# Sample-group attention recorded as a generator and interleaved with the feed-forward groups of prompt tile 1

## The chip, the cores and the metric

The kernel runs on the 8 cores of one Trainium2 chip, the same program on each with its own share of the data: 2048 of 16384 prompt positions (with 128 positions of halo ahead) and 16 of 128 samples. No data passes between cores. The metric is device time in microseconds of the slowest core. The engines of a core are TensorE (PE, with PEld for its weight loads), VectorE (DVE), ScalarE (ACT), GpSimd (POOL) and SyncE (SP); each runs its own list of instructions in order, and they wait for each other by semaphores.

## What is computed

One layer of a decoder trunk, for a prompt and for a group of samples of one token each:

```
h  = rmsnorm(x)
p  = h @ w_in  -> [q (8x64) | k (2x64) | v (2x64) | conv GLU a (512) | conv GLU b (512)]
attention: each query reads itself and the previous 128 positions, sinks, relative bias
conv: GLU -> causal depthwise conv (width 31) -> LayerNorm -> swish
x  = x + concat(attn, conv) @ w_out
x  = x + relu(rmsnorm(x) @ w_up)^2 @ w_down
y  = rmsnorm_final(x)
```

A sample's keys and values are the 128 cached positions and its own. The samples' convolution, feed-forward and norms are the same functions with other state.

## The kernel before

The program is recorded in Python as a list of operations, each with an engine, the buffers that it reads and writes, and (for a DMA) the queue. The order on each engine is the order of recording; `Sched` adds the semaphore waits from the buffers. A wait is left out between operations of one engine that stand more than three places apart (`_skip`).

The startup loads constants and weights, casts `w_up` and `w_down` to bf16 in device memory (`wup_s`, `wdn_s`; 32 loads on POOL's queue), projects the halo and the 16 samples, and does the samples' convolution. Then comes the sample stage, and then eight tiles of 256 positions.

The sample stage goes through its 16 samples one at a time. `samp_A(s)` loads the cache of sample s into `kvff` (two buffers; three or five DMAs on SP's queue), casts it on POOL into `kvfr` (three buffers), transposes the keys on TensorE, copies them to `kTs` on VectorE, and calls `attn_A`, which does four head pairs: score matmuls (L447), bias addition out of PSUM on VectorE into `Ssbx` (L450), maximum (L458) and its negative (L463). `attn_B` then takes the four head pairs again: two exponentials on ScalarE (L488), four transposes of the probabilities on TensorE (L500), a copy out of PSUM on ScalarE (L504), four matmuls with the values (L531) that add up over all samples. `samp_A(s+1)` is recorded ahead of `samp_B(s)`. After the last sample come the normalisation, the output projection (L611), the second norm, and the transposes into `actT1`, whose last columns wait there for tile 7.

A tile has an A-phase (`aphase`, a generator with some 68 steps: norm, projections, attention of two blocks, convolution by diagonal matrices `diag`, output projection, second norm) and a feed-forward stage of 16 groups. A group is `emit_U` (16 matmuls with `w_up`, L972, relu on ScalarE, square on VectorE into `hidr`) and `emit_D` (8 matmuls with `w_down`, L1004, into four PSUM banks held for the tile). U of a group is recorded ahead of D of the group before it. Between the groups of tile t the A-phase of tile t+1 is recorded, eight steps after each group from group 5 on:

```python
emit_D(fg)
if fg == 1 and not last:
    load_x(t + 1)
    nxtA = aphase(t + 1)
    next(nxtA, None)
if nxtA is not None and fg >= 5:
    for _ in range(APF):
        next(nxtA, None)
```

PSUM has eight banks, `ps0` to `ps7`. `nextbank` hands them out in turn and passes over those in `reserved`. In the sample stage two are reserved, for the output of each half of the heads; in a feed-forward stage four.

Of the kernel before, what the change touches and what calls it, by code (L numbers as in the profile page):

```python
# [220 lines left out]
def _record(nc, S, stage):  # L221
# [475 lines left out]
    stage(7)  # L697
    kvff = [T(f"kvff{i}", [128, 2, 256]) for i in range(2)]
    kvfr = [T(f"kvfr{i}", [128, 2, 256], BF16) for i in range(3)]
    for i in range(2):  # L700
        S.op("pool", lambda e, i=i: e.memset(kvff[i][:], 0.0), writes=[bufs[f"kvff{i}"]])
    smat = T("smat", [128, NS * 8])
    S.op("pool", lambda e: e.memset(smat[:], 0.0), writes=B("smat"))
    kTs = [T(f"kTs{i}", [128, 256], BF16) for i in range(2)]
# [4 lines left out]
    zb = T("zb", [128, 256], BF16)  # L709
    S.op("pool", lambda e: e.memset(zb[:], 0.0), writes=B("zb"))  # L710
    for ob_, obb_ in ((ob0k, ob0b), (ob1k, ob1b)):
        S.op("pe", lambda e, ob_=ob_: e.matmul(ob_[:, 0:256], zb[:, 0:128], zb[:, 0:256], start=True, stop=False), reads=B("zb"), writes=[obb_])

    def samp_A(s):
        ff = kvff[s % 2]; ffb = bufs[f"kvff{s % 2}"]
        fr = kvfr[s % 3]; frb = bufs[f"kvfr{s % 3}"]
        n0 = 128 - s
        prs = [(ff[s:128, 0, 0:128], ck_d[s, 0:n0, :]), (ff[s:128, 0, 128:256], cv_d[s, 0:n0, :]),
               (ff[s:s + 1, 1, :], kvs_f[s:s + 1, :])]
        if s > 0:  # L720
            prs += [(ff[0:s, 1, 0:128], ck_d[s, n0:128, :]), (ff[0:s, 1, 128:256], cv_d[s, n0:128, :])]
# [1 line left out]
        S.op("pool", lambda e, ff=ff, fr=fr: e.tensor_copy(fr[:, :, :], ff[:, :, :]), reads=[ffb], writes=[frb])
        kt = kTs[s % 2]; ktb = bufs[f"kTs{s % 2}"]
        tbk, tbb = nextbank()
        tv = tbk[:, :].bitcast(BF16).rearrange("p (c n) -> p c n", c=8)

        def fK(e, fr=fr, tv=tv):
            ins = None
            for slot in range(2):  # L730
                ins = e.transpose(tv[:, slot, :], fr[:, slot, 0:128], identb[:, :])
            return ins
        S.op("pe", fK, reads=[frb, bufs["identb"]], writes=[tbb])
        S.op("dve", lambda e, kt=kt, tv=tv: e.tensor_copy(kt[:, :].rearrange("p (a b) -> p a b", a=2), tv[:, 0:2, :]), reads=[tbb], writes=[ktb])
        return attn_A(s % 2, lambda g, kvh: qsT[kvh * 64:(kvh + 1) * 64, g, :],
                      lambda kvh, kt=kt: kt[kvh * 64:(kvh + 1) * 64, :],
                      B("qsT"), [ktb], False, rowm[:, s:s + 1])

    def samp_B(s, sts):
        st_ = dict(ostate); st_["s"] = s  # L740
        fr = kvfr[s % 3]; frb = bufs[f"kvfr{s % 3}"]
        for _ in attn_B(s % 2, sts, lambda half, kvh, fr=fr: fr[:, half, 128 + kvh * 64:128 + (kvh + 1) * 64], [frb], "sample", st_):
            pass
# [8 lines left out]
    S.op("dve", lambda e: e.tensor_reduce(smt[:, :], smat[:, :].rearrange("p (s h) -> p h s", h=8), AX.X, ALU.add), reads=B("smat"), writes=B("smt"))
    S.op("dve", lambda e: e.tensor_scalar(smt[:, :], smt[:, :], 1e-30, None, ALU.add), reads=B("smt"), writes=B("smt"))
    S.op("dve", lambda e: e.reciprocal(smt[:, :], smt[:, :]), reads=B("smt"), writes=B("smt"))
    ats, atsb = rot("attn", attn, "attn")
    for h in range(8):
        kvh, g = h // 4, h % 4
        ob = ostate["obank"][kvh]; obb = ostate["obankb"][kvh]
        col = g * 128 + kvh * 64
        S.op("act", lambda e, ob=ob, g=g, h=h, col=col: e.activation(ats[:, col:col + 64], ob[:, g * 64:(g + 1) * 64], AF.Copy, scale=smt[:, h:h + 1]),  # L760
             reads=[obb, bufs["smt"]], writes=[atsb])
    transpose_to(ats, 128, 4, lambda: mixsT[:, 0:4, :], atsb, bufs["mixsT"], "dve")

    stage(8)
    wout_block(lambda kc: mixsT[:, kc, 0:NS], NS, xs_t[:, :], B("xs_t"), B("mixsT"))
    h2s, h2sb = rot("hb", hb, "hb")
    rmsnorm(xs_t[:, :], NS, B("xs_t"), None, h2s[0:NS, :], h2sb)
    transpose_to(h2s, NS, 8, lambda: actT2[(NTILE - 1) % 2][:, :, TT:TT + NS], h2sb, bufs[f"actT{(NTILE - 1) % 2}"], "dve", gcm=g2b)
# [364 lines left out]
```

How the kernel before makes its waits and increments, by code:

```python
    def emit_one(self, e, h, final_eng="sp"):  # L133
        if not self.prepared:
            self.prepare()
        esem = self.esem
        waited = {}
        for o in self.streams[e]:
            need = {}
            for d in o.deps:
                if d.dma:
                    key = ("d", id(d.dbuf)); sem = d.dbuf.dsem; val = d.dval
                else:
                    if self._skip(o, d):
                        continue
                    key = ("e", d.eng); sem = esem[d.eng]; val = d.tick
                if key not in need or need[key][1] < val:
                    need[key] = (sem, val)
            for key, (sem, val) in need.items():
                if waited.get(key, 0) >= val:
                    continue
                waited[key] = val
                h.wait_ge(sem, val)
            if o.dma:
                for (out_ap, in_ap) in o.fn:
                    h.dma_start(out=out_ap, in_=in_ap).then_inc(o.dbuf.dsem, 16)
            else:
                ins = o.fn(h)
                if o.sig:
                    ins.then_inc(esem[e], 1)
        if e == final_eng:
            for b in self.dma_bufs:
                if b.dcount > 0:
                    h.wait_ge(b.dsem, b.dcount)
```

## Time and profile before

| | us |
|---|---|
| two runs | 1787.66 and 1844.58 |
| their median | 1816.12 |
| the profiled execution | 1788.5 |
| span of its slowest core | 1787.0 |
| spans of all cores | 1777.3 to 1787.0 |

The mean granted clock of TensorE is 0.80 to 0.81 on all cores. In the profiled execution TensorE is busy 60% of the span, VectorE 38%, ScalarE 30%, POOL 3%. A busy share is an average over stages that differ: a startup up to 242 us, the sample stage from there to 442, the A-phase of tile 0 to 554, and eight feed-forward stages of about 160 us each. A stage is therefore read by itself, in windows and in its timeline.

### The profile page before, as it was taken

How to read it: one execution, taken by the hardware profiler on the slowest of the kernel's cores; microseconds unless marked ns; L12 is line 12 of the kernel's file. 1: busy time of each engine (PE TensorE's matmuls, PEld its weight loads, DVE VectorE, ACT ScalarE, POOL GpSimd, SP SyncE). 2: the span in 40 equal slices, each digit the busy share in tenths (PEclk: the TensorE clock that was granted, in tenths of full speed). 3: DMA queues.
4: the chain of work that ended last, by engine and by line, in shares of the span. 5: the costliest groups of instructions: out<-in, count | busy, mean ns of one | idle time of the engine just before them, and what ended most of it. 6: DMA issues, size and time to landing. Idle time of an engine off the chain costs nothing.

```text
span 1787.0 us, 22915 instructions; the slowest of 8 cores (1777.3 to 1787.0 us)
## 1 busy us (share of the span) xinstructions
PE 1069.4 (60%) x7656; PEld 699.0 (39%) x7656; DVE 687.0 (38%) x1134; ACT 530.3 (30%) x1369; POOL 45.1 (3%) x93
## 2 busy tenths in 40 slices
PE   0310124443647776875777667768667776866795
PEld 0200012221434553554454445535444553545452
DVE  0101135553544434452534344243525434443412
ACT  0200135555332233233323323332322233233211
POOL 2300000000000000000000000000000000000000
PEclk9955555555777898888898888989888898889898
DMA  9999920030002323522441261235226323432362
GB/s 140 151 133 116 113 43 12 13 107 17 1 0 84 118 72 108 201 70 95 165 142 60 82 232 53 98 127 176 72 71 197 110 71 119 153 116 94 116 199 101
DMA packets 53844, 185.23 MB, mean 104 GB/s; under 512 B 7801, under 2 KB 13634, under 8 KB 52978
## 3 DMA queue, kind: packets, MB, share of 16 engines
q1 hardware_dynamic: 48098, 152.83, 26.2%
q0 software_dynamic: 5632, 30.94, 11.8%
q8 instruction: 64, 1.05, 0.2%
q14 instruction: 50, 0.41, 0.1%
HBM read 197.36 MB, written 28.72 MB: 127 GB/s over the span
## 4 chain that ended last, share of the span: by engine, by line
PE 46%; DVE 18%; ACT 13%; SPq 9%; issue 8%; DMA 5%; DVEq 1%; ACTq 0%; POOL 0%; POOLq 0%
PE ps L1004 10%; PE ps L972 9%; SPq L156 9%; PE ps L877 7%; PE ps L559 5%; PE ps L611 4%; DVE s_Ssbx L450 4%; DVE s_st L458 4%; ACT s_Pb L488 3%; ACT s_PTs L504 2%; PE ps L500 2%; PE ps L985 2%; DMA s_arena<-onehot 2%; ACT s_tmpA L431 1%; PE ps L570 1%
## 5 line engine op out<-in xcount | busy, mean ns | idle before, releaser
L972 PE MATMUL ps<-s_actT,s_arena 128*128 128x256 bf16 x1792 | 238.8, 293 | 60.1 <-DVE s_xr L1035 38.7
L1004 PE MATMUL ps<-s_arena,s_hidr 128*128 128x512 bf16 x1024 | 259.4, 397 | 21.4 <-DVE s_hidr L977 21.4
L972 PEld LDWEIGHTS ps<-s_actT,s_arena 128*128 128x128 bf16 x1792 | 185.4, 105 | 111.8 <-issue 72.4
L977 DVE TENSOR_TENSOR s_hidr<-s_rl 128x512 bf16<-128x512 f32 x112 | 76.8, 690 | 242.7 <-ACT s_rl L976 242.6
L1004 PEld LDWEIGHTS ps<-s_arena,s_hidr 128*128 128x128 bf16 x1024 | 100.5, 101 | 132.5 <-issue 50.3
L488 ACT ACTIVATE s_Pb<-s_Ssbx,s_st 128x257 bf16<-128x257 f32 x256 | 131.2, 512 | 65.2 <-DVE s_st L463 27.8
L544 DVE TENSOR_TENSOR s_diag<-s_identb,s_cwcmb 128x3968 bf16<-128x3968 bf16 x32 | 136.6, 4288 | 18.1 <-PE ps L877 18.1
L504 ACT COPY s_PTs<-ps 128x512 bf16<-128x512 bf16 x128 | 75.0, 586 | 225.7 <-PE ps L500 225.7
L976 ACT ACTIVATE s_rl<-ps 128x512 f32<-128x512 f32 x112 | 66.6, 595 | 249.7 <-PE ps L972 247.9
L877 PE MATMUL ps<-s_uT,s_diag 128*128 128x256 bf16 x992 | 133.9, 293 | 9.3 <-DVE s_Ssbx L450 9.3
L559 PE MATMUL ps<-s_hT,s_win 128*128 128x256 bf16 (+1 forms) x904 | 115.1, 292 | 24.3 <-DVE s_hT L418 20.7
L611 PE MATMUL ps<-s_wout,s_mixT 128*128 128x512 bf16 x256 | 71.6, 449 | 88.7 <-DVE s_kT L912 77.9
L500 PE MATMUL ps<-s_identb,s_Pb 128*128 128x128 bf16 x512 | 64.7, 268 | 78.5 <-ACT s_Pb L488 55.5
L559 PEld LDWEIGHTS ps<-s_hT,s_win 128*128 128x128 bf16 x904 | 92.3, 107 | 45.2 <-issue 28.7
L877 PEld LDWEIGHTS ps<-s_uT,s_diag 128*128 128x128 bf16 x992 | 98.6, 104 | 28.4 <-issue 10.2
L450 DVE TENSOR_TENSOR s_Ssbx<-ps,s_bias 128x512 f32<-128x512 f32 x128 | 88.5, 691 | 19.2 <-PE ps L447 18.3
L458 DVE TENSOR_REDUCE s_st<-s_Ssbx 128x2 f32<-128x514 f32 x128 | 88.2, 689 | 13.2
L500 PEld LDWEIGHTS ps<-s_identb,s_Pb 128*128 128x128 bf16 x512 | 41.4, 116 | 104.5 <-issue 102.9
L611 PEld LDWEIGHTS ps<-s_wout,s_mixT 128*128 128x128 bf16 x256 | 27.9, 111 | 132.7 <-issue 113.0
L392 ACT ACTIVATE s_hb<-s_xr 128x1024 bf16<-128x1024 f32 x33 | 34.7, 1051 | 74.0 <-DVE s_xr L614 73.0
L531 PE MATMUL ps<-s_kvfr,s_PTs 128*128 128x64 bf16 x256 | 23.8, 233 | 52.9 <-ACT s_PTs L504 52.9
L414 PE MATMUL ps<-s_identb,s_hb 128*128 128x128 bf16 (+1 forms) x280 | 20.7, 224 | 53.0 <-DVE s_hb L396 53.0
(144 smaller groups left out, 1007.1 us busy)
## 6 DMA issues: line engine op xcount, KB each, us to landing
s_arena<-wup_s SPq DMA_DIRECT2D x128, 512.0 KB, 4.7
s_arena<-wdn_s SPq DMA_DIRECT2D x128, 512.0 KB, 3.8
s_xr<-xin SPq DMA_DIRECT2D x17, 512.0 KB, 4.3
wup_s<-wup POOLq DMA_DIRECT2D x16, 512.0 KB, 85.1
wdn_s<-wdn POOLq DMA_DIRECT2D x16, 512.0 KB, 89.7
y<-s_xr POOLq DMA_DIRECT2D x16, 512.0 KB, 3.1
s_win<-win POOLq DMA_DIRECT2D x8, 448.0 KB, 17.8
s_wout<-wout POOLq DMA_DIRECT2D x8, 256.0 KB, 35.5
```

The costliest lines, as they stand in the source:

```text
L156: h.dma_start(out=out_ap, in_=in_ap).then_inc(o.dbuf.dsem, 16)
L450: S.op("dve", lambda e, sbk=sbk, hp=hp, Sx=Sx: e.tensor_tensor(Sx[:, 2 * hp:2 * hp + 2, 0:256], sbk[:, :].rearrange("p (a b) -> p a b", a= ...
L458: S.op("dve", lambda e, hp=hp, st=st, Sx=Sx: e.tensor_reduce(st[:, 0:2], Sx[:, 2 * hp:2 * hp + 2, 0:257], AX.X, ALU.max), reads=[sxb], wri ...
L488: S.op("act", lambda e, pb=pb, h=h, st=st, i=i, acc_ap=acc_ap, Sx=Sx: e.activation(pb[:, i, 0:257], Sx[:, h, 0:257], AF.Exp, bias=st[:, 2 ...
L500: ins = e.transpose(tv[:, i * 2 + half, :], pb[:, i, half * 128:(half + 1) * 128], identb[:, :])
L504: S.op("act", lambda e, pt=pt, tv=tv: e.copy(pt[:, :, :], tv[:, 0:4, :]), reads=[tbb], writes=[ptb])
L544: S.op("dve", lambda e, dg=dg: e.tensor_tensor(dg[:, :, :], identb[:, :].unsqueeze(1).to_broadcast([128, 31, 128]), cwcmb[:, cc, :].unsque ...
L559: ins = e.matmul(bk[:, 0:N], win[:, kc, col0:col0 + 128], rhs_fn(kc), start=(kc == 0), stop=(kc == 7))
L611: ins = e.matmul(bk_[0:P, :], mix_fn(kc), wout[:, kc, half * 512:(half + 1) * 512], start=(kc == 0), stop=(kc == 7))
L877: ins = e.matmul(bk[:, 0:TT], dg[:, j, :], uT[:, cc, 2 + j:2 + j + TT], start=(j == 0), stop=(j == 30))
L972: ins = e.matmul(bk[:, fc * TT:(fc + 1) * TT], wu[:, kc, fc * 128:(fc + 1) * 128], aT[:, kc, 0:TT], start=(kc == 0), stop=(kc == 7))
L1004: ins = e.matmul(acc[b][half][0][:, :], hd[:, fc, b * 128:(b + 1) * 128], wd[:, fc, half * 512:(half + 1) * 512], start=(f == 0), stop=(f ...
```

## The change

The sample stage becomes a generator, `sample_gen`, which is not run ahead of tile 0 but between the feed-forward groups of tile 1: 14 steps after each of groups 0 to 5, the rest up to group 7. In this tile the A-phase of tile 2 begins after group 7 and goes on with 13 steps after each group from 9 on, where other tiles take 8 from group 5 on. The sample loads go from SP's queue to POOL's. The two output banks become one bank with two halves, so that the stop flag of the last matmul moves. `_skip` no longer leaves out a wait of a DMA for an earlier operation of its own engine. The work is the same.

```diff
@@ class Sched
     def _skip(o, d):
+        if o.dma:
+            return False
         if d.eng == o.eng:
@@ attn_B
-                                           start=False, stop=(s_ == NS - 1 and half == 1 and (g0 + i) == 3))
+                                           start=False, stop=(s_ == NS - 1 and half == 1 and (g0 + i) == 3 and kvh == 1))
@@ _record
-    ob0k, ob0b = nextbank()
-    ob1k, ob1b = nextbank()
-    reserved.add(bank_index(ob0k)); reserved.add(bank_index(ob1k))
-    ostate = {"smat": smat, "smatb": bufs["smat"], "obank": [ob0k, ob1k], "obankb": [ob0b, ob1b], "s": 0}
+    def sample_gen():
...
+        obk_, obb_ = nextbank()
+        reserved.add(bank_index(obk_))
+        ostate = {"smat": smat, "smatb": bufs["smat"], "obank": [obk_[:, 0:256], obk_[:, 256:512]], "obankb": [obb_, obb_], "s": 0}
...
-        S.dma("sp", prs, reads=B("kvs_f"), writes=[ffb])
+            S.dma("pool", prs, reads=B("kvs_f"), writes=[ffb])
...
-    pend = samp_A(0)
-    for s in range(NS):
-        nxt = samp_A(s + 1) if s + 1 < NS else None
-        samp_B(s, pend)
-        pend = nxt
+        pend = samp_A(0)
+        yield
+        for s in range(NS):
+            nxt = samp_A(s + 1) if s + 1 < NS else None
+            yield
+            yield from samp_B(s, pend)
+            pend = nxt
...
+    sgen = sample_gen()
     load_x(0)
     run_all(aphase(0))
...
             emit_D(fg)
+            if t == SAMPLE_TILE:
+                if fg == 1:
+                    load_x(t + 1)
+                if fg < 7:
+                    for _ in range(14):
+                        next(sgen, None)
+                elif fg == 7:
+                    run_all(sgen)
+                    nxtA = aphase(t + 1)
+                    next(nxtA, None)
+                elif fg >= 9:
+                    for _ in range(13):
+                        next(nxtA, None)
+                continue
             if fg == 1 and not last:
```

On SP's queue at the end of the startup, behind the small load `ind`, the first rows were the loads of samples 0 and 1 (`ck` and `cv` are the caches, `kvs_f` the samples' own keys and values):

```order
L156 DMA s_ind<-ind 96x16
L156 DMA s_kvff<-ck 128x128
L156 DMA s_kvff<-cv 128x128
L156 DMA s_kvff<-s_kvs_f 1x16x16
L156 DMA s_kvff<-ck 127x128
L156 DMA s_kvff<-cv 127x128
```

Now, three lines further down in the file, x of tile 0 stands there and then the feed-forward weights:

```order
L159 DMA s_arena<-sc 96x2560
L159 DMA s_arena<-cwrep 96x2560
L159 DMA s_ind<-ind 96x16
L159 DMA s_xr<-xin 128x1024 x2
L159 DMA s_arena<-wup_s 128x2048
L159 DMA s_arena<-wdn_s 128x2048
```

All 78 sample loads have left SP's queue, and x has moved up to their place.

On TensorE in the sample stage, one sample stood so before, with `ps` the bank, `kTs` the keys of sample 2 and `Pb` the probabilities of sample 1 (score matmuls, then probability transposes and value matmuls in turn):

```order
L731 MATMUL ps2<-s_identb,s_kvfr2 128x128 x2
L447 MATMUL ps3<-s_kTs0,s_qsT 128x256 x2
L447 MATMUL ps4<-s_kTs0,s_qsT 128x256 x2
L447 MATMUL ps5<-s_kTs0,s_qsT 128x256 x2
L447 MATMUL ps0<-s_kTs0,s_qsT 128x256 x2
L500 MATMUL ps1<-s_identb,s_Pb0 128x128 x4
L531 MATMUL ps6<-s_kvfr1,s_PTs0 128x64 x4
L500 MATMUL ps2<-s_identb,s_Pb1 128x128 x4
```

Now, inside tile 1, for samples 3 and 2, with the first piece of feed-forward work after group 0's samples (`actT1`, `hidr`; one of its eight down-projection rows is shown):

```order
L732 MATMUL ps1<-s_identb,s_kvfr0 128x128 x2
L450 MATMUL ps3<-s_kTs1,s_qsT 128x256 x2
L450 MATMUL ps0<-s_kTs1,s_qsT 128x256 x2
L450 MATMUL ps1<-s_kTs1,s_qsT 128x256 x2
L450 MATMUL ps3<-s_kTs1,s_qsT 128x256 x2
L503 MATMUL ps0<-s_identb,s_Pb0 128x128 x4
L534 MATMUL ps2<-s_kvfr2,s_PTs0 128x64 x4
L503 MATMUL ps1<-s_identb,s_Pb1 128x128 x4
L534 MATMUL ps2<-s_kvfr2,s_PTs1 128x64 x4
L978 MATMUL ps3<-s_actT1,s_arena 128x256 x16
L1010 MATMUL ps4<-s_arena,s_hidr2 128x512
```

The first probability transposes used to write a bank last used by the sample before, and now write `ps0`, which the second score tile had five rows higher; the feed-forward matmuls stand between two head pairs of one sample.

On POOL in tile 1, after the stores of tile 0's result (before, POOL held at this place only the stores, since the memsets and casts stood ahead of tile 0 and the loads on SP):

```order
L159 DMA y<-s_xr 128x1024 [waits es_dve] x2
L704 MEMSET s_kvff0 128x512
L704 MEMSET s_kvff1 128x512
L706 MEMSET s_smat 128x128
L712 MEMSET s_zb 128x512
L159 DMA s_kvff0<-ck 128x128 [waits es_pool]
L159 DMA s_kvff0<-cv 128x128
L159 DMA s_kvff0<-s_kvs_f 1x16x16
L724 CAST s_kvfr0<-s_kvff0 128x512 [waits ds_kvff0]
L159 DMA s_kvff1<-ck 127x128 [waits es_pool]
```

The load of a sample has moved behind the cast of the sample before it, on one queue.

## Rows read from the trace of the kernel before

**Rows 1.** Windows: span, then PE, PEld, DVE, ACT, POOL busy, granted clock, DMA share, GB/s.

```profile
193.00:242.00 49.00, 1.42 (x10) 0.67 (x10) 6.61 (x14) 1.34 (x5) 0.84 (x2) 0.50 0.84 101
242.00:431.00 189.00, 80.76 (x666) 48.09 (x666) 99.10 (x198) 109.27 (x324) 8.97 (x15) 0.50 0.12 38
714.00:868.00 154.00, 114.63 (x796) 77.19 (x796) 64.56 (x101) 47.51 (x115) 0.59 (x2) 0.88 0.32 113
```

**Rows 2.** SP's DMA issues in order of time: start, duration, engine, line, transfer.

```profile
96.89 0.53 SPq L156 DMA_DIRECT2D s_ind<-ind  x1
...
100.06 132.75 SPq L156 DMA_DIRECT2D s_kvff<-cv  x1
```

**Rows 3.** DMA issues: transfer, count, size, us from issue to landing.

```profile
s_ind<-ind SPq DMA_DIRECT2D x1, 6.0 KB, 71.4
```

**Rows 4.** SP's queue: packets, MB, share; 105:115, 175:185, 215:225 us.

```profile
q1 hardware_dynamic: 61, 0.46, 20.8%
...
q1 hardware_dynamic: 66, 0.03, 1.8%
...
q1 hardware_dynamic: 6, 0.00, 0.1%
```

**Rows 5.** Two samples in the timeline, first probability transposes and next sample's start.

```profile
244.53 0.61 PE L500 MATMUL ps<-s_identb,s_Pb 128*128 128x128 bf16 x4
...
254.69 0.29 DVE L734 COPY s_kTs<-ps 128x256 bf16<-128x256 bf16 x1 [3.11 <-PE ps L731]
...
255.88 0.69 DVE L450 TENSOR_TENSOR s_Ssbx<-ps,s_bias 128x512 f32<-128x512 f32 x1 [0.90 <-PE ps L447]
...
256.10 0.61 PE L500 MATMUL ps<-s_identb,s_Pb 128*128 128x128 bf16 x4
...
257.54 0.37 PE L531 MATMUL ps<-s_kvfr,s_PTs 128*128 128x64 bf16 x4 [0.82 <-ACT s_PTs L504]
...
257.65 0.69 DVE L450 TENSOR_TENSOR s_Ssbx<-ps,s_bias 128x512 f32<-128x512 f32 x1
...
258.73 0.59 PE L500 MATMUL ps<-s_identb,s_Pb 128*128 128x128 bf16 x4 [0.82 <-ACT s_Pb L488]
```

**Rows 6.** End of the sample stage and start of tile 0, timeline.

```profile
431.81 5.76 PE L611 MATMUL ps<-s_wout,s_mixsT 128*16 128x512 bf16 x16 [0.78 <-DVE s_mixsT L423]
...
450.41 1.41 DVE L396 TENSOR_SCALAR s_hb<-s_xr,s_st 128x1024 bf16<-128x1024 f32 x2
...
455.12 6.93 PE L559 MATMUL ps<-s_hT,s_win 128*128 128x256 bf16 x40 [1.96 <-DVE s_hT L418]
```

**Rows 7.** First up-projection of tile 0, TensorE timeline.

```profile
554.03 6.10 PE L972 MATMUL ps<-s_actT,s_arena 128*128 128x256 bf16 x32 [1.86 <-DVE s_actT L418]
```

**Rows 8.** Tile 1's feed-forward stage, TensorE timeline.

```profile
714.41 6.12 PE L972 MATMUL ps<-s_actT,s_arena 128*128 128x256 bf16 x32 [6.45 <-DVE s_xr L1035]
...
722.09 1.91 PE L972 MATMUL ps<-s_actT,s_arena 128*128 128x256 bf16 x16
...
727.79 1.91 PE L972 MATMUL ps<-s_actT,s_arena 128*128 128x256 bf16 x16 [2.06 <-ACT s_hb L392]
...
736.07 3.13 PE L1004 MATMUL ps<-s_arena,s_hidr 128*128 128x512 bf16 x8 [2.90 <-DVE s_hidr L977]
...
746.43 1.06 PE L414 MATMUL ps<-s_identb,s_hb 128*128 128x128 bf16 x16
...
864.65 3.69 PE L1004 MATMUL ps<-s_arena,s_hidr 128*128 128x512 bf16 x16
```

**Rows 9.** Score matmuls inside a feed-forward stage, where few PSUM banks rotate.

```profile
776.21 0.38 PE L447 MATMUL ps<-s_kT,s_qT 64*128 64x256 bf16 x2 [1.32 <-DVE s_Ssbx L450]
```

**Rows 10.** POOL's timeline: its memsets, and the last store of tile 0.

```profile
86.53 1.03 POOL L701 MEMSET s_kvff<- 128x512 f32 x2
...
718.16 0.54 POOL L156 DMA_DIRECT2D y<-s_xr  x1 [4.12 <-DVE s_xr L398]
```

**Rows 11.** Stores issued by POOL: us to landing.

```profile
DMA to landing us min/median/max: 2.9/3.1/4.9
```

More of the change, by code:

```diff
@@ L19 @@
 NB = TT // 128
+SAMPLE_TILE = 1
 APF = 8
@@ L695, in _record @@
     conv_tail(NS, lambda cc: mixsT[:, 4 + cc, 0:NS], bufs["mixsT"])
[L697 to L704, printed above, removed]
-    ob0k, ob0b = nextbank()
@@ L706, in _record @@
-    ob1k, ob1b = nextbank()
-    reserved.add(bank_index(ob0k)); reserved.add(bank_index(ob1k))
-    ostate = {"smat": smat, "smatb": bufs["smat"], "obank": [ob0k, ob1k], "obankb": [ob0b, ob1b], "s": 0}
[L709 to L721, printed above, removed]
-        S.dma("sp", prs, reads=B("kvs_f"), writes=[ffb])
[L723 to L743, printed above, removed]
-    pend = samp_A(0)
-    for s in range(NS):
-        nxt = samp_A(s + 1) if s + 1 < NS else None
-        samp_B(s, pend)
-        pend = nxt
-    reserved.discard(bank_index(ob0k)); reserved.discard(bank_index(ob1k))
-    smt = T("smt", [128, 8])
@@ L752, in _record @@
[L752 to L768, printed above, removed]
+    def sample_gen():
+        kvff = [T(f"kvff{i}", [128, 2, 256]) for i in range(2)]
+        kvfr = [T(f"kvfr{i}", [128, 2, 256], BF16) for i in range(3)]
+        for i in range(2):
+            S.op("pool", lambda e, i=i: e.memset(kvff[i][:], 0.0), writes=[bufs[f"kvff{i}"]])
+        smat = T("smat", [128, NS * 8])
+        S.op("pool", lambda e: e.memset(smat[:], 0.0), writes=B("smat"))
+        kTs = [T(f"kTs{i}", [128, 256], BF16) for i in range(2)]
+        obk_, obb_ = nextbank()
+        reserved.add(bank_index(obk_))
+        ostate = {"smat": smat, "smatb": bufs["smat"], "obank": [obk_[:, 0:256], obk_[:, 256:512]], "obankb": [obb_, obb_], "s": 0}
+        zb = T("zb", [128, 512], BF16)
+        S.op("pool", lambda e: e.memset(zb[:], 0.0), writes=B("zb"))
+        S.op("pe", lambda e: e.matmul(obk_[:, :], zb[:, 0:128], zb[:, :], start=True, stop=False), reads=B("zb"), writes=[obb_])
+        def samp_A(s):
+            ff = kvff[s % 2]; ffb = bufs[f"kvff{s % 2}"]
+            fr = kvfr[s % 3]; frb = bufs[f"kvfr{s % 3}"]
+            n0 = 128 - s
+            prs = [(ff[s:128, 0, 0:128], ck_d[s, 0:n0, :]), (ff[s:128, 0, 128:256], cv_d[s, 0:n0, :]),
+                   (ff[s:s + 1, 1, :], kvs_f[s:s + 1, :])]
+            if s > 0:
+                prs += [(ff[0:s, 1, 0:128], ck_d[s, n0:128, :]), (ff[0:s, 1, 128:256], cv_d[s, n0:128, :])]
+            S.dma("pool", prs, reads=B("kvs_f"), writes=[ffb])
+            S.op("pool", lambda e, ff=ff, fr=fr: e.tensor_copy(fr[:, :, :], ff[:, :, :]), reads=[ffb], writes=[frb])
+            kt = kTs[s % 2]; ktb = bufs[f"kTs{s % 2}"]
+            tbk, tbb = nextbank()
+            tv = tbk[:, :].bitcast(BF16).rearrange("p (c n) -> p c n", c=8)
+            def fK(e, fr=fr, tv=tv):
+                ins = None
+                for slot in range(2):
+                    ins = e.transpose(tv[:, slot, :], fr[:, slot, 0:128], identb[:, :])
+                return ins
+            S.op("pe", fK, reads=[frb, bufs["identb"]], writes=[tbb])
+            S.op("dve", lambda e, kt=kt, tv=tv: e.tensor_copy(kt[:, :].rearrange("p (a b) -> p a b", a=2), tv[:, 0:2, :]), reads=[tbb], writes=[ktb])
+            return attn_A(s % 2, lambda g, kvh: qsT[kvh * 64:(kvh + 1) * 64, g, :],
+                          lambda kvh, kt=kt: kt[kvh * 64:(kvh + 1) * 64, :],
+                          B("qsT"), [ktb], False, rowm[:, s:s + 1])
+        def samp_B(s, sts):
+            st_ = dict(ostate); st_["s"] = s
+            fr = kvfr[s % 3]; frb = bufs[f"kvfr{s % 3}"]
+            yield from attn_B(s % 2, sts, lambda half, kvh, fr=fr: fr[:, half, 128 + kvh * 64:128 + (kvh + 1) * 64], [frb], "sample", st_)
+        pend = samp_A(0)
[5 more added lines that the diff above has]
+            pend = nxt
+        reserved.discard(bank_index(obk_))
+        smt = T("smt", [128, 8])
+        S.op("dve", lambda e: e.tensor_reduce(smt[:, :], smat[:, :].rearrange("p (s h) -> p h s", h=8), AX.X, ALU.add), reads=B("smat"), writes=B("smt"))
+        S.op("dve", lambda e: e.tensor_scalar(smt[:, :], smt[:, :], 1e-30, None, ALU.add), reads=B("smt"), writes=B("smt"))
+        S.op("dve", lambda e: e.reciprocal(smt[:, :], smt[:, :]), reads=B("smt"), writes=B("smt"))
+        ats, atsb = rot("attn", attn, "attn")
+        for h in range(8):
+            kvh, g = h // 4, h % 4
+            ob = ostate["obank"][kvh]; obb = ostate["obankb"][kvh]
+            col = g * 128 + kvh * 64
+            S.op("act", lambda e, ob=ob, g=g, h=h, col=col: e.activation(ats[:, col:col + 64], ob[:, g * 64:(g + 1) * 64], AF.Copy, scale=smt[:, h:h + 1]),
+                 reads=[obb, bufs["smt"]], writes=[atsb])
+        yield
+        transpose_to(ats, 128, 4, lambda: mixsT[:, 0:4, :], atsb, bufs["mixsT"], "dve")
+        yield
+        wout_block(lambda kc: mixsT[:, kc, 0:NS], NS, xs_t[:, :], B("xs_t"), B("mixsT"))
+        yield
+        h2s, h2sb = rot("hb", hb, "hb")
+        rmsnorm(xs_t[:, :], NS, B("xs_t"), None, h2s[0:NS, :], h2sb)
+        transpose_to(h2s, NS, 8, lambda: actT2[(NTILE - 1) % 2][:, :, TT:TT + NS], h2sb, bufs[f"actT{(NTILE - 1) % 2}"], "dve", gcm=g2b)
```

## The prediction

> **What bounds the kernel now.** I read the busy shares in slices first, then windows by stage, then the timeline of the stages that the change touches. Three stretches matter [rows 1]. From 193 to 242 us every compute engine is nearly idle while the DMA engines are 84% busy: the sample stage waits for its caches behind the weight casts. From 242 to 431 us the sixteen samples run with TensorE at the lower of its two levels (granted clock 0.50, 1.2 of 2.4 GHz) and no engine full: ScalarE is busy 109 of 189 us. It is a chain in series: a head pair's probability transposes stand at 256.10, the next pair's at 258.73, and a sample takes 11.57 us (244.53 to 256.10) [rows 5]. Behind it, in tile 1, TensorE is busy 115 of 154 us at 0.88 [rows 1]. So the sample stage is paid in full before tile 0, and the question is what it costs inside tile 1.
>
> All sums are made against the profiled execution, 1788.5 us (span 1787.0 plus 1.5). It belongs with the shorter of the two runs (1787.66); their median, 1816.12, lies halfway to another run 57 us longer, so I forecast against 1788.5. About 2%, or 36 us, is what a measurement of this kernel can tell from no change.
>
> **Startup: what is taken out.** Tile 0's first projection stands at 455.12 [rows 6]; after the change it waits for x, the norms and the transposes, and no longer for samples. x is now next in SP's queue after `ind`, which was issued at 96.89 and took 71.4 us to land, so at 168.3 the queue reaches x [rows 2, 3]. Two loads of 128 rows are 256 packets of 4 KB. During the casts SP's queue moved 66 small packets in 10 us, or 61 larger ones (0.46 MB) [rows 4]. At 6.1 per us x is in by 210. The diagonals and the first block's norm are done by then, since VectorE and ScalarE are free from 193. From the scaling to the projection took 4.7 us for two blocks (450.41 to 455.12) [rows 6]; for one block, with its square ahead, I take 5.5. That gives 215.8: tile 0 starts **239.3 us earlier**. The bounds: at 6.6 packets per us x lands at 207 (gain 242). If the queue is stopped as it was from 215 to 225, when it moved 6 packets and SP sat 132.75 us in one issue [rows 2, 4], x lands with the end of the casts at 242 (gain 207). I take 210, because that stop began only with the second sample's load of 127 rows, and x has 128, like the first sample's loads that moved at 66.
>
> The Trainium skill has a rule for the stop: DMA: Bandwidth & Descriptors, "Why a DMA increments its semaphore by 16 and not by 1", says that a load is spread over the largest number of engines up to 16 that divides its outer size, so 128 partitions use 16 engines and 127 use one. By that rule x cannot be stopped like that and 239 stands; without it 207 would be as likely. The trace agrees as far as it goes: the stop came with 127 rows.
>
> **Tile 1: what is put in.** I follow TensorE from 722.1 (times of before), where two up-projections and one down-projection are done [rows 8].
>
> First wait. POOL now issues the sample loads, after tile 0's last store at 718.16 [rows 10]. Memsets, about 1.6 (the two large ones took 1.03), three issues of 0.54, 3.1 to land (the stores' median) and a cast of 0.6 put the first sample's keys at 725.6. The second sample's loads queue on POOL behind that cast: five issues, 3.1, 0.6, so 732. VectorE is then still in sample 0's scores until 734.3 (four reads from 727.3 on, 1.77 apart, as 255.88 to 257.65 [rows 5]), and the first probability transposes come 3.7 after the key copy, at 738.1. **16 us**, all on TensorE's path, because its queue is in order. Bounds: 11 with nothing but the loads, 24 if landings take 4.9 or more [rows 11].
>
> The chain itself. From the first probability transposes to the end of the output projection before: 244.53 to 437.57 [rows 5, 6], **193 us**. The work is the same, and it is the same chain.
>
> Fewer banks. Six PSUM banks rotated before; now the four accumulators and one output bank are held and three rotate. In the order the probability transposes of sample s write the bank that the second score tile of sample s+1 had, so they wait until VectorE has read it. From the key copy at 254.69, that read begins at 257.65 and lasts 0.69, so ends 3.65 later; before, the transposes stood 1.41 later, at 256.10 [rows 5]. That is 2.3 us more, once for each of 15 samples: **35 us**. The same wait shows now in a prompt stage, where score matmuls stand 1.32 us for VectorE's read [rows 9]. Bounds: 0 (if something else already waits as long) and 40.
>
> The bursts. Inside the samples come five bursts of one up- and one down-projection, each 14 generator steps apart. Between output matmuls (end 257.91) and the next transposes (258.73) TensorE is idle 0.8 us [rows 5], and that is all that a burst can use without delaying the chain, since the relu stands in ScalarE's queue ahead of the next exponentials. A burst is 32 matmuls' worth of 256 columns; after an idle stretch that took 6.12 us, warm 3.7 (two of 1.91) [rows 8]. So between 2.9 and, all at the lower clock, 6.8 each; I take 6.1 less 0.8, since the stage ran at 0.50 [rows 1]: **26.5 us**.
>
> The rest of the tile. Groups 6 to 9 come before the next A-phase, 4 times 3.7, and the waits behind the diagonals (2.06 and 2.90 [rows 8]) move there: 19.8. The A-phase took 121.9 us with ten groups in it (746.43 to 868.3), so 85 without; tile 0's, which had no groups, took 98.9 (455.12 to 554.03) [rows 6 to 8] with the extra mask and a cold start. So groups are hardly hidden in it at any density. With six groups and 3 us lost to the denser packing: 110. Moving the denser steps costs next to nothing, between -5 and +8.
>
> Sum: 16 + 193 + 35 + 26.5 + 19.8 + 110 = 400.3, against 146.2 (722.1 to 868.3) before: **254.1 us more**. Less 239.3, the change costs 14.8 us: **1803 us**. The wait in the dependency rule for DMAs on their own engine costs nothing: such a load would wait for the same cast by the queue's order.
>
> **Rivals.** *It overlaps as the title says.* No bank wait, and bursts at full clock cost 2.9 each: 35 and 12 us less, 1756; with a burst hidden altogether, 1742. For it: ScalarE was busy only 109 of 189 us [rows 1]. Against it: the order puts whole bursts between pieces of one chain, and ScalarE's relu ahead of the exponentials. Chance 0.14.
>
> *x comes with the end of the casts.* The startup gives back 207 and not 239: 1835, slower by 2.6%. For it: rows 2 and 4, where the queue stood still. It decides from a landing at about 231; above that the time passes the 2%. Chance 0.16.
>
> *POOL's queue bounds the samples.* Load, cast, load, cast stand in order, so a sample cannot be shorter than five issues (2.7), a landing and a cast (0.6). With 3.1 that is 6.4, under the 13.9 of a sample here; with 4.9, 8.2. It decides from a landing of 10.6 us; at 13 the time is 1839. Chance 0.05. The Trainium skill, SBUF — State Buffer, "Who interferes with whom", speaks against the move to POOL: while VectorE runs an operation in its two-port mode, GpSimd is locked out for the whole of it and cannot write descriptors. By rows, five issues that each wait for the longest VectorE operation there (0.69) would make 9.9, still under 13.9; no row here shows the lock, as the stores issue in 0.54.
>
> *The change does not interleave* (runs the samples in one piece in tile 1) would have the same chain, and five groups at 3.7 behind it in place of the bursts, 1795; the order shows that it does interleave.
>
> **How the numbers follow.** The forecast has 0.65. Its own range, 1775 to 1828, takes the bursts at 2.9 to 6.8, the banks at 0 to 40 and the first wait at 11 to 24, not all at one end. For 8 in 10 the range takes in the late x and half of the first rival: 1762 to 1842. Faster by over 2% needs most of the overlap (below 1752): 0.11. Slower (over 1824): the late x, POOL's queue and the top of the forecast's own range, 0.24. Same: 0.65.
>
> **What would show it.** In the profile after, tile 0's first projection should stand near 216; x's loads should land near 189 and 210. Tile 1 should last some 408 us from first up-projection to last down-projection, against 154, with TensorE at or near 0.50 through the samples, a sample every 13.9 us between bursts, and its first transposes waiting for VectorE. Wrong would be: x after 231, a tile 1 under 360 us, or casts on POOL that wait for DMA in steady state.

## The result, and the profile after

The changed kernel takes 1821.48 us (median of 11 runs, 1817.24 to 1843.99) and the kernel before 1786.59 (10 runs). The ratio is 1.0207, 95% interval 1.018 to 1.0234: slower by some 37 us (the medians differ by 34.9), where 14.8 was forecast. In the profiled execution of the changed kernel cores 4 to 7 were disturbed (granted clock 0.786, against 0.805 on cores 0 to 3), so all rows of it here are core 3's.

The stores of y on POOL mark the ends of tiles 0 and 1. First core 3 of the kernel before, then of the changed kernel (start, duration, engine, line, transfer, and in brackets the idle time ahead and what ended it):

```profile
716.10 0.57 POOL L156 DMA_DIRECT2D y<-s_xr  x1 [321.41 <-DVE s_xr L1035]
...
873.13 0.53 POOL L156 DMA_DIRECT2D y<-s_xr  x1 [151.80 <-DVE s_xr L398]
```

```profile
490.01 0.57 POOL L159 DMA_DIRECT2D y<-s_xr  x1 [403.38 <-DVE s_xr L1055]
...
905.12 0.59 POOL L159 DMA_DIRECT2D y<-s_xr  x1 [195.26 <-DVE s_xr L1055]
```

Tile 0 ends 226.1 us sooner, and tile 1 takes 415.1 us in place of 157.0, 258.1 more. The difference, 32.0, is that of core 3's spans (1782.8 and 1814.7): all of it lies in these two terms, and the later tiles give nothing back. Core 3 lies at one end, though. In the mean of cores 0 to 3, tile 0 ends 223.5 us sooner (490.6 in place of 714.1) and tile 1 takes 253.9 more (412.6 in place of 158.6). Forecast were 239.3 and 254.1, so tile 1 came as forecast, and the miss sits in the startup. TensorE's timeline of core 3 from tile 0's first projection to its first up-projection, then ScalarE's around the hole in it:

```profile
219.49 5.97 PE L562 MATMUL ps<-s_hT,s_win 128*128 128x256 bf16 x40 [1.54 <-DVE s_hT L421]
...
243.70 4.06 PE L562 MATMUL ps<-s_hT,s_win 128*128 128x256 bf16 x24 [12.14 <-ACT s_kT L843]
...
330.69 5.79 PE L978 MATMUL ps<-s_actT,s_arena 128*128 128x256 bf16 x32 [1.55 <-DVE s_actT L421]
```

```profile
214.09 1.06 ACT L395 ACTIVATE s_hb<-s_xr 128x1024 bf16<-128x1024 f32 x1 [19.73 <-DMA s_xr<-xin]
...
224.73 0.38 ACT L840 ACTIVATE s_qT<-ps 128x256 bf16<-128x256 f32 x1 [0.49 <-PE ps L562]
243.19 0.37 ACT L843 CAST s_kT<-ps 128x256 bf16<-128x256 f32 x1 [18.07 <-DMA wdn_s<-wdn]
```

x came at 214 (forecast 210) and the first projection at 219.5 (215.8). But then the key copy stood 18.07 us, and the row names what ended it: a weight cast's DMA. TensorE ran out of banks behind it and idled 12.14 us, so tile 0's A-phase took 111.2 us. Rows 6 and 7 give 98.9 for core 6 of the kernel before; in the mean of cores 0 to 3 it went from 100.7 to 113.4.

Tile 1 of core 3, in pieces: the first up-projection, the first probability transposes of samples 0 and 1, one burst, the output projection, the start of tile 2's A-phase and the last down-projection:

```profile
490.94 5.88 PE L978 MATMUL ps<-s_actT,s_arena 128*128 128x256 bf16 x32 [6.79 <-DVE s_xr L1055]
...
514.81 0.58 PE L503 MATMUL ps<-s_identb,s_Pb 128*128 128x128 bf16 x4 [1.14 <-DVE s_Ssbx L453]
...
528.71 0.59 PE L503 MATMUL ps<-s_identb,s_Pb 128*128 128x128 bf16 x4 [1.18 <-DVE s_Ssbx L453]
...
545.31 0.58 PE L503 MATMUL ps<-s_identb,s_Pb 128*128 128x128 bf16 x4 [0.93 <-ACT s_Pb L491]
...
546.95 3.45 PE L978 MATMUL ps<-s_actT,s_arena 128*128 128x256 bf16 x16
550.24 1.89 PE L1010 MATMUL ps<-s_arena,s_hidr 128*128 128x512 bf16 x8
552.42 0.38 PE L503 MATMUL ps<-s_identb,s_Pb 128*128 128x128 bf16 x4 [0.29 <-ACT s_Pb L491]
...
756.31 6.29 PE L614 MATMUL ps<-s_wout,s_mixsT 128*16 128x512 bf16 x16 [0.68 <-DVE s_mixsT L426]
...
787.55 1.78 PE L417 MATMUL ps<-s_identb,s_hb 128*128 128x128 bf16 x16
...
897.20 1.89 PE L1010 MATMUL ps<-s_arena,s_hidr 128*128 128x512 bf16 x8
```

The period, from one sample's first transposes to the next sample's, is 13.90 (514.81 to 528.71), with the transposes waiting for VectorE's read of the score tile, as in rows 9. Around a burst, transposes stand 7.11 us apart (545.31 to 552.42) where 2.7 is usual (rows 5: 2.63), so this burst costs 4.4. The five periods with a burst in them are 17.6 to 19.9 us long, and all five bursts cost 21.9 together. From the first up-projection to the end of the last down-projection it is 408.2 us; rows 8 gave 154.

The windows (span, busy times, granted clock, DMA share, GB/s) of tile 1's samples, of their end, and of the rest of the tile answer to rows 1:

```profile
490.00:725.00 235.00, 111.27 (x749) 62.40 (x750) 104.57 (x205) 99.09 (x288) 51.53 (x100) 0.57 0.14 43
725.00:768.00 43.00, 20.83 (x136) 10.56 (x135) 10.75 (x22) 19.30 (x56) 0.00 (x0) 0.64 0.09 29
768.00:905.00 137.00, 93.32 (x637) 62.59 (x634) 60.98 (x97) 42.84 (x107) 0.00 (x0) 0.83 0.20 72
```

With feed-forward work between the samples no engine is half busy, and TensorE stays mostly at the lower level (0.57).

### The profile page after: what moved, and what is told of

Same layout as the page of the kernel before. It is cut to its first block, busy times and chain, and to the rows that moved or that the text cites. A ratio compares the mean times of both kernels' runs of the same rounds, so it can differ in the third digit from the quotient of the medians.

```text
span 1837.3 us, 22875 instructions; the slowest of 8 cores (1810.2 to 1837.3 us)
## 1 busy us (share of the span) xinstructions
PE 1118.1 (61%) x7655; PEld 717.2 (39%) x7655; DVE 686.9 (37%) x1134; ACT 532.2 (29%) x1369; POOL 84.2 (5%) x171
## 4 chain that ended last, share of the span: by engine, by line
PE 47%; DVE 17%; ACT 15%; issue 9%; another core or an unknown queue 6%; DMA 5%; SPq 1%; DVEq 1%; ACTq 1%; POOL 0%; POOLq 0%
PE ps L1010 9%; PE ps L978 9%; PE ps L882 7%; PE ps L562 5%; PE ps L614 4%; ACT s_Pb L491 4%; DVE s_Ssbx L453 4%; PE ps L503 3%; DVE s_st L461 3%; ACT s_PTs L507 2%; PE ps L991 2%; DMA s_arena<-onehot 2%; ACT s_tmpA L434 1%; DMA y<-s_xr 1%
## 5 line engine op out<-in xcount | busy, mean ns | idle before, releaser
L978 PE MATMUL ps<-s_actT,s_arena 128*128 128x256 bf16 x1792 | 259.8, 309 | 62.1 <-DVE s_xr L1055 35.4
L1010 PE MATMUL ps<-s_arena,s_hidr 128*128 128x512 bf16 x1024 | 264.9, 403 | 11.8 <-DVE s_hidr L983 11.7
L978 PEld LDWEIGHTS ps<-s_actT,s_arena 128*128 128x128 bf16 x1792 | 194.7, 110 | 122.5 <-issue 74.3
L882 PE MATMUL ps<-s_uT,s_diag 128*128 128x256 bf16 x992 | 143.5, 306 | 9.6 <-DVE s_Ssbx L453 9.6
L562 PE MATMUL ps<-s_hT,s_win 128*128 128x256 bf16 (+1 forms) x904 | 115.1, 292 | 32.4 <-DVE s_hT L421 19.9
L882 PEld LDWEIGHTS ps<-s_uT,s_diag 128*128 128x128 bf16 x992 | 102.7, 108 | 32.8 <-issue 10.5
L159 POOL DMA_DIRECT2D y<-s_xr x16 | 8.6, 539 | 1517.3 <-DVE s_xr L401 754.8
## 6 DMA issues: line engine op xcount, KB each, us to landing
s_win<-win POOLq DMA_DIRECT2D x8, 448.0 KB, 17.6
```

What stands on the lines that cost most here:

```text
L562: ins = e.matmul(bk[:, 0:N], win[:, kc, col0:col0 + 128], rhs_fn(kc), start=(kc == 0), stop=(kc == 7))
L882: ins = e.matmul(bk[:, 0:TT], dg[:, j, :], uT[:, cc, 2 + j:2 + j + TT], start=(j == 0), stop=(j == 30))
L978: ins = e.matmul(bk[:, fc * TT:(fc + 1) * TT], wu[:, kc, fc * 128:(fc + 1) * 128], aT[:, kc, 0:TT], start=(kc == 0), stop=(kc == 7))
L1010: ins = e.matmul(acc[b][half][0][:, :], hd[:, fc, b * 128:(b + 1) * 128], wd[:, fc, half * 512:(half + 1) * 512], start=(f == 0), stop=(f ...
```

## Experiments

**Theory 1**: the samples are a chain in series, so work put between its links that is longer than their gaps is paid for; three rotating banks lengthen it; and tile 0 is held by the casts through the key buffer. The rivals stand with each run.

**1. Casts free of the key buffer.** The casts are recorded with `reads=B("kT")`, to start them after the halo's key copy. So whoever writes `kT` next waits for all 32 of them. (The line for `wdn_s` is changed likewise.)

```diff
-    S.op("act", lambda e, bk=bk: e.copy(kT[:, 0:128], bk[:, 0:128]), reads=[bb], writes=B("kT"))
+    bufs["castgo"] = Buf("castgo")
+    S.op("act", lambda e, bk=bk: e.copy(kT[:, 0:128], bk[:, 0:128]), reads=[bb], writes=B("kT", "castgo"))
...
-        S.dma("pool", [(wup_s[fg * 128:(fg + 1) * 128, :], wup_d[fg * 128:(fg + 1) * 128, :])], reads=B("kT"), writes=[wsc[fg]])
+        S.dma("pool", [(wup_s[fg * 128:(fg + 1) * 128, :], wup_d[fg * 128:(fg + 1) * 128, :])], reads=B("castgo"), writes=[wsc[fg]])
```

> The changed kernel, with the weight casts no longer recorded as readers of the key buffer (they wait for a marker that the halo's key copy writes). Theory 1: in tile 0's A-phase the key copy waits for the last cast, because the casts are readers of the buffer that it writes, and TensorE stood 8.7 to 14.1 us behind it. Then that gap goes, tile 0's first up-projection comes some 10 us sooner (321 where it was 331), and the time falls from 1821 to about 1810. Rival: the casts' traffic itself slows ScalarE or its instructions; then the gap stays where it is and the time stays at 1821.

Measured: 1802.66 us, ratio to before 1.0076 (1.0051 to 1.0102). ScalarE and TensorE of core 3:

```profile
221.70 0.38 ACT L841 ACTIVATE s_qT<-ps 128x256 bf16<-128x256 f32 x1 [0.49 <-PE ps L562]
222.51 0.37 ACT L844 CAST s_kT<-ps 128x256 bf16<-128x256 f32 x1 [0.43 <-PE ps L562]
```

```profile
224.00 7.15 PE L562 MATMUL ps<-s_hT,s_win 128*128 128x256 bf16 x64
```

The copy follows at once and the projections run through, while the casts go on. The rival falls. (In the changed kernel the gap on TensorE was 5.6 to 14.1 us on the eight cores; the 8.7 above leaves out two of them.) From first projection to first up-projection the eight cores now need 97.3 to 101.3 us, where the changed kernel needed 109.6 to 117.6. In the mean of cores 0 to 3 the A-phase is 14.3 us shorter, the first projection 1.5 later, and the span 17.3 shorter; tile 1 and the later tiles account for some 4 of that, and why is not traced. The medians differ by 18.8.

**2. One piece, banks held.** All sample steps stand behind group 0 of tile 1.

```diff
-                if fg < 7:
-                    for _ in range(14):
-                        next(sgen, None)
+                if fg == 0:
+                    run_all(sgen)
```

> The changed kernel, but all sample steps stand in one piece after group 0 of tile 1, with the four accumulators held as before. Theory 1 (a burst delays the chain by more than the group costs behind it): five bursts at 4.4 us each go, and five groups of 3.5 to 3.7 us stand behind the samples instead, so the time is 1817, at most 5 us from the changed kernel. Rival (bursts are mostly hidden in the chain's gaps): the five groups come on top and the time is 1835 to 1840. The sample period stays 13.9 us by both.

Measured: 1822.85 us, ratio 1.0192 (1.0155 to 1.0229); tile 1 takes 411.8 to 415.9 us on the eight cores, against 410.0 to 415.2 interleaved. Interleaving in bursts gains nothing over no interleaving, as theory 1 says; the rival's 1835 is excluded. On core 3 the stretch from the first transposes to the end of the output projection is 22.8 us shorter without bursts, and the one from there to tile 2's A-phase 20.7 longer: a group behind the samples costs 4.1 where 3.5 to 3.7 was expected, and so the few microseconds that theory 1 had hoped for do not come.

**3. One piece between the tiles.** The block for tile 1 in the loop goes, and the samples run ahead of the accumulators.

```diff
+        if t == SAMPLE_TILE:
+            run_all(sgen)
         acc = [[nextbank() for half in range(2)] for b in range(NB)]
```

> The changed kernel, but the samples stand in one piece between tile 0 and tile 1, before the accumulators are held, so that seven banks rotate; tile 1 then goes as any other tile. Theory 1 (three rotating banks cost 2.3 us a sample, bursts and the shortened A-phase the rest): a sample takes 11.6 us, tile 1 about 157 us as before, the samples with their first wait and tail about 210, the start 226 sooner: 1770 to 1775, which is faster than before. Rival (the samples are as slow here because of POOL's loads, not because of banks): period 13.9 and 1805 to 1810.

Measured: 1783.86 us, ratio 0.9988 (0.9971 to 1.0006): 38 below the changed kernel and level with the kernel before, but some 10 above the expectation. TensorE of core 3 at the start of the stage, with the first transposes of samples 1 and 2:

```profile
498.78 0.59 PE L713 MATMUL ps<-s_zb 128*128 128x512 bf16 x1 [12.95 <-POOL s_zb L712]
502.94 0.37 PE L732 MATMUL ps<-s_identb,s_kvfr 128*128 128x128 bf16 x2 [3.57 <-POOL s_kvfr L724]
...
524.31 0.61 PE L503 MATMUL ps<-s_identb,s_Pb 128*128 128x128 bf16 x4
...
535.78 0.61 PE L503 MATMUL ps<-s_identb,s_Pb 128*128 128x128 bf16 x4
```

The period is 11.47 with seven banks, on the same POOL loads, so POOL does not set it. But POOL's clears and first loads stand behind tile 0's two stores, and TensorE waits 12.95 and 3.57 us for them.

**4. The kernel before, with three more banks held.**

```diff
     reserved.add(bank_index(ob0k)); reserved.add(bank_index(ob1k))
+    held = [bank_index(nextbank()[0]) for _ in range(3)]
+    reserved.update(held)
```

> The kernel before with three more banks held through its sample stage, so that three rotate instead of six. Theory 1: the first probability transposes of a sample wait for VectorE's read of the next sample's score tile, the period goes from 11.57 to 13.9 us, 15 times 2.3: 35 us more, 1822. Rival (the order in the tile, not the banks, makes 13.9): no change, 1787.

Measured: 1822.25 us, ratio 1.0186 (1.0146 to 1.0225). Core 3, first transposes of two samples:

```profile
301.39 0.58 PE L500 MATMUL ps<-s_identb,s_Pb 128*128 128x128 bf16 x4 [1.18 <-DVE s_Ssbx L450]
...
315.28 0.59 PE L500 MATMUL ps<-s_identb,s_Pb 128*128 128x128 bf16 x4 [1.18 <-DVE s_Ssbx L450]
```

The period is 13.89 in the old place, with nothing interleaved: the banks alone make it. 1.86% of 1786 is 33 us, 26 to 40 by the interval; 35 had been worked out.

**5. One piece at the start.** The first edit, and the samples once more moved (the block for tile 1 in the loop goes, as in run 3):

```diff
     load_x(0)
     run_all(aphase(0))
+    run_all(sgen)
```

> The first and third edits together, with the samples moved once more: casts no longer readers of the key buffer, and all samples in one piece between tile 0's A-phase and its first feed-forward group, where no store of y stands ahead of their loads on POOL. Theory 1: the third run lost some 17 us because POOL's sample loads and clears stood behind the stores of tile 0 (TensorE idle 12.95 and 3.57 us for them); here the first loads have landed by 331, so of 1784 these 17 go, and the key wait's 14 to 19 as in the first run: 1749 to 1753. Rival (the first loads' wait is POOL's own time wherever it stands): 1766. The period stays 11.5 us by both.

Measured: 1753.03 us, ratio 0.9832 (0.9794 to 0.9871). TensorE of core 3: end of the A-phase, first samples, first up-projection:

```profile
313.33 1.01 PE L417 MATMUL ps<-s_identb,s_hb 128*128 128x128 bf16 x8 [3.56 <-DVE s_hb L399]
314.13 0.63 PE L714 MATMUL ps<-s_zb 128*128 128x512 bf16 x1
314.55 0.42 PE L733 MATMUL ps<-s_identb,s_kvfr 128*128 128x128 bf16 x2
...
520.96 5.33 PE L980 MATMUL ps<-s_actT,s_arena 128*128 128x256 bf16 x32
```

The keys of the first sample are there when TensorE asks. How the gain over run 3 splits can be read on core 3, where tile 1 ends 30.2 us sooner. Some 15 us lie in the startup: the A-phase, free of the cast wait, ends at 314, where run 3's ends at 330. The place behind the stores accounts for some 9.5, not 17: in run 3 222.7 us pass from tile 0's last down-projection to tile 1's first up-projection, here 206.6 from the A-phase to tile 0's, but here TensorE also waits 6.44 us between tiles 0 and 1, which run 3's longer wait contained. The remaining 5 or so are not traced. The earlier start with the casts freed, the samples kept whole and seven banks in rotation is faster than either kernel.

**6. Head pairs one ahead.** In the fifth kernel the two exponentials and the transposes of a pair (`stage1`) are recorded before the copy and the value matmuls of the pair before it (`stage2`).

```diff
-            yield from samp_B(s, pend)
+            for hp in range(4):
+                u = stage1(s, hp, pend)
+                if prev is not None:
+                    stage2(prev)
+                prev = u
+                yield
```

> The fifth kernel, with the exponentials and transposes of the next head pair recorded ahead of the copy and value matmuls of the one before, so that ScalarE has work while TensorE transposes. Theory 1 (a sample is a chain in series and no engine is full: ScalarE was busy 109 of 189 us): the period falls from 11.5 to 8 us, ScalarE's own time with gaps, and the time by 50 to 60 us, to about 1695. Rival (VectorE's scores, 7.1 us a sample plus waits, or the banks already set the period): period 10.5 or more, 1735.

Measured: 1701.3 us, ratio 0.9538 (0.9495 to 0.9582). TensorE and ScalarE of core 3:

```profile
386.03 0.61 PE L757 MATMUL ps<-s_identb,s_Pb 128*128 128x128 bf16 x4
...
394.23 0.61 PE L757 MATMUL ps<-s_identb,s_Pb 128*128 128x128 bf16 x4
```

```profile
386.74 0.59 ACT L767 COPY s_PTs<-ps 128x512 bf16<-128x512 bf16 x1 [1.41 <-PE ps L757]
```

The period is 8.20, and ScalarE waits only once in a sample. 16 times 3.27 is 52, and the medians differ by 51.7. The stage was a series, and the overlap lay inside it.

**7. Down-projections in pieces.** `emit_Dq` emits two of the eight matmuls.

```diff
+            if t == SAMPLE_TILE and 0 < fg < 6:
+                for k in range(14):
+                    next(sgen, None)
+                    if k % 3 == 2:
+                        emit_Dq(fg, k // 3)
+                continue
```

> The changed kernel, with the down-projection of groups 1 to 5 cut into four pieces of two matmuls that stand three sample steps apart; the up-projections stay whole. Theory 1 (a piece of about 0.9 us at the lower clock fits into the 0.82 to 0.93 us that TensorE idles in the chain, a whole burst does not): each burst costs what its up-projection costs, some 2.4 us in place of 4.4, so the time is about 10 us below the changed kernel, 1811. Rival (any work between the steps of the chain delays it by its full length): four pieces at 0.9 each cost 3.6 and the time stays at 1821 or comes to 1830.

Measured: 1821.1 us, ratio 1.0209 (1.0147 to 1.027): no gain. That is the rival's time, but not for the rival's reason. TensorE of core 3:

```profile
543.02 0.58 PE L503 MATMUL ps<-s_identb,s_Pb 128*128 128x128 bf16 x4 [0.93 <-ACT s_Pb L491]
...
544.66 3.57 PE L978 MATMUL ps<-s_actT,s_arena 128*128 128x256 bf16 x16
550.26 0.38 PE L503 MATMUL ps<-s_identb,s_Pb 128*128 128x128 bf16 x4 [2.02 <-ACT s_Pb L491]
...
565.34 0.37 PE L534 MATMUL ps<-s_kvfr,s_PTs 128*128 128x64 bf16 x4 [0.82 <-ACT s_PTs L507]
565.52 1.04 PE L1027 MATMUL ps<-s_arena,s_hidr 128*128 128x512 bf16 x2
566.53 0.59 PE L503 MATMUL ps<-s_identb,s_Pb 128*128 128x128 bf16 x4
...
580.45 0.58 PE L503 MATMUL ps<-s_identb,s_Pb 128*128 128x128 bf16 x4 [0.82 <-ACT s_Pb L491]
...
582.04 1.04 PE L1027 MATMUL ps<-s_arena,s_hidr 128*128 128x512 bf16 x2
...
587.19 0.59 PE L503 MATMUL ps<-s_identb,s_Pb 128*128 128x128 bf16 x4 [1.18 <-DVE s_Ssbx L453]
```

A piece between two head pairs is hidden: value matmuls end at 565.71, and the next transposes stand 0.82 behind them, as they do without a piece. So the rival falls for most pieces. Only the three that stand ahead of the next sample's key transposes cost anything, some 0.85 each (580.45 to 587.19 is 6.74, where it is 5.89 without a piece). All up-projections and pieces together cost 25.7 us on core 3, where the changed kernel's bursts cost 21.9. But the up-projection alone still makes 7.24 us between two transposes, 2.02 of them idle. ScalarE's timeline of the changed kernel shows why:

```profile
550.50 0.60 ACT L982 ACTIVATE s_rl<-ps 128x512 f32<-128x512 f32 x1 [3.92 <-PE ps L978]
550.99 0.51 ACT L491 ACTIVATE s_Pb<-s_Ssbx,s_st 128x257 bf16<-128x257 f32 x1
```

The relu stands ahead of the exponentials and waits 3.92 us for the up-projection; only then do they run, and in the changed kernel the down-projection lay beside them.

**8. The relu later as well.** The relu and square of a burst are recorded one sample step later; with `late`, `emit_U` hands them back as a function.

```diff
-                emit_U(fg + 1)
+                rsq = emit_U(fg + 1, late=late)
...
                     next(sgen, None)
+                    if k == 0:
+                        rsq()
```

> The seventh kernel, with the relu and square of the up-projections in the bursts recorded one sample step later, behind the next head pair's exponentials and copy. Theory 1, mended after the seventh run: a burst costs 4.4 us because the relu stands ahead of the exponentials in ScalarE's queue and waits for the up-projection; down-projections hid behind that, so cutting them alone gave nothing. With the relu later the next transposes wait only for TensorE: from 7.1 us between two transposes to about 4.9, five times 2.2: 11 us below the changed kernel, 1810. Rival (the bank that the up-projection holds for longer delays the next tiles instead): 1821 or more.

Measured: 1813.73 us, ratio 1.0173 (1.0143 to 1.0202), some 6 us less than the changed kernel by the ratios, with intervals that overlap. In the fourth burst of this kernel the relu reads a bank that the next sample's tiles have taken meanwhile, so part of y comes out wrong, and the time is no more than a hint; run 10 repeats it without that.

**9. Interleaved, with pairs ahead.** The changed kernel with the edits of runs 1 and 6; at a sample's fourth pair `stage2` follows at once.

> The changed kernel's interleaving with the first edit (casts no readers of the key buffer) and with the head pairs of a sample one ahead, as in the sixth, but only within a sample. Theory 1 (three rotating banks bound the samples in tile 1: nine tiles pass through them in each sample, and each score tile waits for VectorE): the period falls much less than the 3.3 us that the sixth run gained with seven banks, to 12 to 13 us, and the time to 1780 to 1790. Rival (the series of ScalarE and TensorE sets it here too): period 10.5, 1750.

Measured: 1747.94 us, ratio 0.9808 (0.9781 to 0.9834). Two samples of core 3:

```profile
512.04 0.59 PE L757 MATMUL ps<-s_identb,s_Pb 128*128 128x128 bf16 x4 [1.18 <-DVE s_Ssbx L453]
...
522.30 0.59 PE L757 MATMUL ps<-s_identb,s_Pb 128*128 128x128 bf16 x4 [1.18 <-DVE s_Ssbx L453]
```

The expectation fell, and the rival's time held: the period is 10.26, 3.6 below the changed kernel's, where the pairs one ahead gained 3.3 with seven banks in run 6. The waits for VectorE are still there. So with three banks the series set most of the period too, and the banks do not bound it by themselves. How much they add in this order is not separated: 10.26 lies 2.1 above run 6's 8.20, but there the pairs also ran ahead across the border between two samples.

**10. The relu later in four bursts.** As run 8, with the relu ahead of the fourth burst's sample step.

> The eighth kernel with the relu later in four of the five bursts: in the fourth the next sample step takes five banks, of which one is the up-projection's, so there the relu stays ahead. Theory 1 (as in the eighth run, where two transposes around a burst stood 5.0 us apart in place of 7.1, and the next pair 0.5 later for the relu): four times 1.6, some 6 us below the changed kernel, 1815. Rival (the gain of the eighth run came from that fourth burst alone): 1821.

Measured: 1825.25 us beside 1809.58 for the kernel before (medians), ratio 1.0126 (1.0043 to 1.0209): too wide to tell theory from rival. The trace tells more: tile 1 takes 406.5 to 411.9 us on the eight cores (the changed kernel 410.0 to 415.2), and at the first burst of core 3:

```profile
545.14 0.59 PE L503 MATMUL ps<-s_identb,s_Pb 128*128 128x128 bf16 x4 [0.93 <-ACT s_Pb L491]
...
546.78 3.57 PE L978 MATMUL ps<-s_actT,s_arena 128*128 128x256 bf16 x16
550.14 0.54 PE L503 MATMUL ps<-s_identb,s_Pb 128*128 128x128 bf16 x4
...
553.19 0.38 PE L503 MATMUL ps<-s_identb,s_Pb 128*128 128x128 bf16 x4 [1.40 <-ACT s_Pb L491]
```

Transposes stand 5.0 apart, and the next pair 3.05: 2.1 less than in the changed kernel, and 0.7 more (there 552.42 to 554.81, 2.39). All bursts and pieces together cost 17.9 us on core 3, where the changed kernel's bursts cost 21.9. The mechanism is seen; its few microseconds of the whole are not resolved.

## Why the prediction was wrong

The forecast was "same", and the kernel is slower by 1.8 to 2.3%; the time itself lies in the range.

- **Startup, the step that failed.** "Tile 0's first projection ... after the change it waits for x, the norms and the transposes, and no longer for samples", and the whole tile was moved with it, 239.3 us. Measured on core 3: 235.4 at the first projection (454.85 to 219.49), 225.4 at the first up-projection (556.10 to 330.69); in the mean of cores 0 to 3, 237.2 and 224.4. So the start came nearly as forecast, and the A-phase behind it, put at no change, grew by 12.7. I looked for what holds the first projection, and not for what each step of the moved A-phase waits for. Its key copy waits for the last cast, since the casts are recorded as readers of `kT`; before, the samples' 200 us covered that. Run 1 shows it: without the wait the A-phase is 14.3 us shorter. The late x that I had as a rival did not come (214); the casts held tile 0 at another place. That the gain still lay between my bounds of 242 and 207 is luck: they were drawn for a late x.
- **First wait in tile 1**: 16 by the forecast, transposes 23.7 us behind the first up-projection; measured 23.9. Right, and by the path described: the first sample's key transposes stand 10.8 us behind the first up-projection (11.2 by the forecast), the second's 19.7, behind VectorE's scores of the first (19.9).
- **Chain, banks and bursts**: 193, 35 and 26.5, together 254.5; from the first transposes to the end of the output projection it is 247.8 (514.81 to 762.6). The banks' 2.3 a sample was right (13.90; run 4 shows it by itself). The bursts were mis-sized: 4.4 each in place of 5.3. The reason given, the relu ahead of the exponentials, holds. The burst shown lasted 5.2 us (546.95 to 552.13), not 6.1, and 5.2 less the gap of 0.8 would give 4.4 as well; but with the down-projection gone from it the cost stayed (7.24 in run 7, 7.11 before), so the length of the whole burst does not count, since the down-projection hides behind the relu's wait. The upper bound of 6.8 forgot to take off the 0.8.
- **Rest of the tile**: 129.8 forecast, 136.5 measured (762.6 to 899.1). This makes up for the chain, so that tile 1 came to 408.2 where 408 stood: that the sum is so close is luck, since two errors of 7 us cancel. The excess lies in groups 6 to 9, which took 25.0 us (762.6 to 787.55) in place of 19.8; the denser A-phase took 111.5 in place of 110.
- **Rivals.** It does not overlap: run 2 without any interleaving costs the same. POOL's queue did not bound the samples (run 3: 11.47 on POOL's loads; in the changed kernel 13 of core 3's 16 casts waited for TensorE, and only the first three for a load), though its order behind the stores cost TensorE some 16 us of waiting there. Without interleaving the forecast had 8 us less than with it; run 2 has no less, since the groups behind the samples cost as much as the bursts. That the wait added in `_skip` costs nothing was not tried by itself.

The Trainium skill's rule on 128 rows (DMA: Bandwidth & Descriptors, "Why a DMA increments its semaphore by 16 and not by 1") spoke for 210 and not 242 for x. The traces agree: x came at 214, and from 215 to 225 us SP's queue moved 63 packets on core 3 of the changed kernel, where run 4, with the 127-row loads on it as before, moved 7. The Trainium skill's lock-out (SBUF — State Buffer, "Who interferes with whom") does not show: POOL issues a sample load in 0.48 to 0.56 us throughout run 3's first samples. No run here tells whether VectorE was in that mode there.
